# Multiplying each normalised tile with the first gate and the first up block at once, in a one-core transformer layer

## The chip, the cores and the metric

The kernel runs on one core of a Trainium2 chip. The metric is the time of one execution in microseconds (us), as the median of several runs. Its engines: TensorE (PE) multiplies, ScalarE (ACT) applies functions and copies, VectorE (DVE) works elementwise, GpSimd (POOL) does a little of both, and SyncE (SP) starts transfers. Each has its own stream of instructions, and they meet at semaphores.

## The reference

One step of one layer for 512 prompt tokens and 8 x 16 sample tokens, width 1024. What matters here are its two feed-forward parts, one ahead of the mixer and one behind it:

```python
def modulate(x, g, shift, scale):
    return rms_norm(x, g) * (1 + scale[:, None, :]) + shift[:, None, :]

def swiglu(h, w_in, w_out):
    gate, up = jnp.split(h @ w_in, 2, axis=-1)          # w_in: 1024 x (2 * 2816)
    return (jax.nn.silu(gate) * up) @ w_out

mod = ada_params(c, w_ada, b_ada)                        # adaLN: 9 rows of 1024 per sequence
x = residual(x, swiglu(modulate(x, g_norm[0], mod[:, 0], mod[:, 1]), w_ffn1_in, w_ffn1_out), ...)
# ... the mixer: mLSTM heads and differential attention ...
x = residual(x, swiglu(modulate(x, g_norm[4], mod[:, 6], mod[:, 7]), w_ffn2_in, w_ffn2_out), ...)
```

## The kernel before

All 640 tokens stay in SBUF. Every float32 product is made of three matmuls in a rounded format: each operand is split into a high part (`w_hi`, `h_t_hi`, a rounding copy on ACT) and a low part (`w_lo`, `h_t_lo`, a subtraction on DVE), and high x high, high x low and low x high are summed in PSUM. The weights come in by DMA as `w_raw`. All these matmuls are issued by one helper, `mm`, at L949, so the trace has them all on that line.

**The norm ahead of a product** (`norm(p, product)`, p = 0, 1, 2, on PE at L993, on ACT at L627, on DVE at L1564; p = 0 and 2 are ahead of the feed-forward parts). The width of 1024 is 8 tiles k of 128. For each tile PE transposes five 128 x 128 pieces of `x_norm` (L1003) into PSUM; ACT and DVE scale and shift them (`modulated`, L641, L1580, L1581); ACT makes `h_t_hi` (L634) and DVE `h_t_lo` (L1519). PE runs three tiles ahead with its transposes: in step k it transposes tile k and multiplies tile k - 3. What it multiplies with is the argument `product`.

**The feed-forward product.** The 2816 columns of the gate half and of the up half are 22 blocks of 128 each. A turn n takes gate block n and up block n. `ffn_block(s, k)` (L1010) is what tile k gives to one block: six matmuls of 320 columns (three pairs), s = 0 for gate and 1 for up. The gate block sums in PSUM banks 0 and 1, the up block in banks 2 and 3. `ffn_mm(s, n)` (L1029) is a whole block, 8 tiles, 48 matmuls. It waits for the weights (`f_hi`, `f_lo`) and for its banks (`f_silu` for gate, `f_act` for up).

**What hangs on a block.** When the gate block of turn n is complete (`f_mm[0]`), ACT applies silu (`ffn_silu`, L657). When the weight buffer is free by the same semaphore, ACT makes the high part of the next gate block's weights (`ffn_hi`, L652) and DVE the low part (`ffn_lo`, L1519). When the up block is complete (`f_mm[1]`), DVE multiplies silu and up (`ffn_act`, L1597), and the next up weights are split. There is one buffer per side, so the next weights can be split only when the block before is complete.

**The order around the change.** It is written out by hand, engine by engine. In the first norm only the first gate block is multiplied (`ffn_first`, L1018). In the first feed-forward part, each turn also computes a piece of the adaLN rows: `ada_mm` (L961, 16 matmuls of 256 columns from `w_hi` and `w_lo` of a larger buffer, split by ACT at L614 and DVE at L1519) and `ada_tr` (L975), four tiny matmuls that turn the piece after ACT copied it to `mod_rows` (L619). PE's order in a turn is gate block, `ada_mm`, up block, `ada_tr`. On ACT the order in a turn of the loop is gate `w_hi`, up `w_hi`, adaLN `w_hi`, silu, copy to `mod_rows`. The second feed-forward part has no adaLN work. Loops (`Fori`) hold turns 1 to 21; turn 0 is written out.

Of the kernel before, what the change touches and what calls it, by code (L numbers as in the profile page):

```python
# [8 lines left out]
KT = D // P  # L9
# [6 lines left out]
FT = DFF // P  # L16
# [13 lines left out]
ADA_FIRST = 2 * D // ADA_COLS // 2  # L30
# [77 lines left out]
def build(nc, i, o):  # L108

    with ExitStack() as ctx:  # L110
# [153 lines left out]
        f_hi = [sem(f"f_hi{s}") for s in range(2)]  # L264
        f_lo = [sem(f"f_lo{s}") for s in range(2)]
        f_mm = [sem(f"f_mm{s}") for s in range(2)]
# [680 lines left out]
        def _(pe):  # L947
# [62 lines left out]
            def ffn_block(s, k):  # L1010
                wh, wl = ffn_view(WH, s), ffn_view(WL, s)
                for w, h, first, last in ((wh, HTH, True, False), (wh, HTL, False, False), (wl, HTH, False, True)):
                    for a in range(2):
                        q = mm(PS[:, 2 * s + a, 0:HALF], w[:, k, :], h[:, k, a * HALF:(a + 1) * HALF],
                               k == 0 and first, k == KT - 1 and last)
                return q

            def ffn_first(n):  # L1018

                def product(k):  # L1020
                    if k == 0:
                        pe.wait_ge(f_hi[0], n + 1)
                        pe.wait_ge(f_lo[0], n + 1)
                    q = ffn_block(0, k)
                    if k == KT - 1:
                        q.then_inc(f_mm[0], 1)
                return product

            def ffn_mm(s, n):  # L1029

                pe.wait_ge(f_hi[s], n + 1)
                pe.wait_ge(f_lo[s], n + 1)
                pe.wait_ge(f_act if s else f_silu, n)
                for k in range(KT):
                    q = ffn_block(s, k)
                q.then_inc(f_mm[s], 1)
# [71 lines left out]


            norm(0, ffn_first(0))  # L1110
            def rest_of_turn(m):
                ada_mm(1, ADA_FIRST + m)
                ffn_mm(1, m)
                ada_tr(1, ADA_FIRST + m)
            rest_of_turn(0)
            with pe.Fori(1, FT) as m:
                ffn_mm(0, m)
                rest_of_turn(m)

            ffn_out(0)  # L1120
            pe.wait_ge(gate_rows, 4)
# [375 lines left out]
                    q.then_inc(g_half, 1)  # L1497
            pe.wait_ge(y_copied, 4 * NT)
            pe.wait_ge(f_silu, FT)
            norm(2, ffn_first(FT))  # L1500
            ffn_mm(1, FT)
            with pe.Fori(FT + 1, 2 * FT) as n:
                ffn_mm(0, n)
                ffn_mm(1, n)
# [625 lines left out]
```

## Time and profile before

| | |
|---|---|
| median of 3 runs | 1561.15 us (1555.73 to 1561.9) |
| span of the profiled execution | 1558.6 us |
| PE busy | 1442.8 us, 93% |
| DVE busy | 613.1 us, 39% |
| ACT busy | 534.0 us, 34% |
| mean granted PE clock | 0.944 |

The profiled execution has no time of its own beside its span, first to last instruction; the median lies 2.55 us above it. The span in 40 slices shows where PE is not full (digits are tenths of a slice, PEclk the granted clock in tenths of 2.4 GHz):

```profile
PE   3899999999999996999999578896999999999996
PEclk9899999999999997999985667997999999999998
```

A slice is 39 us. The first norm is in the second slice (51 to 69 us), the norm ahead of the mixer in the sixteenth, the norm ahead of the second feed-forward part (called the second norm below) in the twenty-eighth (1073 to 1092 us). Slices of 9 between them are the feed-forward and mixer products.

### The profile page before, as it was taken

Reading aid. Unit: us, or ns where it says so; the run is one execution under the profiler, and the core shown is the slowest. Engines: PE = TensorE matmul, PEld = TensorE weight load, DVE = VectorE, ACT = ScalarE, POOL = GpSimd, SP = SyncE. Lnnn points to the kernel's source line nnn. Section 1 sums busy time; section 2 is a strip of 40 time slices with the busy share of each in tenths; the row PEclk is TensorE's granted clock in tenths of the full one; section 3 lists DMA queues with packets and bytes.
Section 4 is the critical chain, followed back from the end, with each engine's and each line's share of the span. In section 5 each row is a group of like instructions: output and inputs, shape, how many; then the busy total and the mean of one; then the engine's idle time right before and its main releaser. Section 6 shows DMA issues by size and latency. Waiting matters only on the chain.

```text
span 1558.6 us, 22071 instructions
## 1 busy us (share of the span) xinstructions
PE 1442.8 (93%) x8396; PEld 1266.6 (81%) x8396; DVE 613.1 (39%) x929; ACT 534.0 (34%) x883; POOL 62.0 (4%) x84
## 2 busy tenths in 40 slices
PE   3899999999999996999999578896999999999996
PEld 2799999999987885988877235585999999998885
DVE  3633333333354546442523773226212221224445
ACT  6622322332344436522211435426212121223433
POOL 0000000000010000000000421300000000010000
PEclk9899999999999997999985667997999999999998
DMA  9334434434343222222230324110222222212223
GB/s 306 109 122 123 132 121 123 133 121 124 118 140 109 75 74 66 100 75 82 88 89 0 72 83 133 43 27 28 68 80 68 81 67 81 67 58 77 74 74 108
DMA packets 164901, 144.96 MB, mean 93 GB/s; under 512 B 10185, under 2 KB 139473, under 8 KB 164858
## 3 DMA queue, kind: packets, MB, share of 16 engines
q1 hardware_dynamic: 163514, 140.57, 28.7%
q0 software_dynamic: 1344, 3.81, 0.9%
q8 instruction: 27, 0.44, 0.1%
q14 instruction: 16, 0.13, 0.0%
HBM read 137.41 MB, written 6.43 MB: 92 GB/s over the span
## 4 chain that ended last, share of the span: by engine, by line
PE 87%; DVE 6%; ACT 3%; issue 2%; DMA 1%; SPq 0%; DVEq 0%; ACTq 0%
PE ps L949 84%; DVE resid L1650 1%; DVE max_den L1934 1%; PE ps L1003 1%; DMA resid<-in_x_sample 1%; PE ps L1402 1%; DVE w_lo L1519 1%; ACT probs L856 1%; DVE probs L1943 1%; ACT x_norm L591 0%; DVE y L1614 0%; ACT x_norm L596 0%; PE ps L1106 0%; ACT h_t_hi L634 0%; PE ps L1164 0%
## 5 line engine op out<-in xcount | busy, mean ns | idle before, releaser
L1519 DVE TENSOR_TENSOR w_lo<-w_raw,w_hi 128x1024 fp32r<-128x1024 f32 (+3 forms) x222 | 270.7, 1219 | 514.5 <-ACT w_hi L652 260.1
L949 PE MATMUL ps<-h_t_hi,w_hi 128*128 128x320 f32 x1408 | 325.4, 312 | 3.8 <-DVE h_t_lo L1519 2.3
L949 PE MATMUL ps<-h_t_lo,w_hi 128*128 128x320 f32 x1408 | 322.0, 310 | 0.0
L949 PE MATMUL ps<-h_t_hi,w_lo 128*128 128x320 f32 x1408 | 321.6, 310 | 0.0
L949 PEld LDWEIGHTS ps<-h_t_hi,w_hi 128*128 128x128 f32 x1408 | 234.5, 189 | 6.5 <-ACT h_t_hi L634 4.5
L949 PEld LDWEIGHTS ps<-h_t_hi,w_lo 128*128 128x128 f32 x1408 | 236.5, 188 | 0.0
L949 PEld LDWEIGHTS ps<-h_t_lo,w_hi 128*128 128x128 f32 x1408 | 236.3, 189 | 0.0
L652 ACT ACTIVATE w_hi<-w_raw 128x1024 fp32r<-128x1024 f32 x88 | 93.1, 1058 | 233.5 <-PE ps L949 233.5
L949 PE MATMUL ps<-w_hi,act_hi 128*128 128x512 f32 x440 | 172.7, 393 | 0.0
L949 PE MATMUL ps<-w_lo,act_hi 128*128 128x512 f32 x440 | 171.3, 389 | 0.0
L949 PE MATMUL ps<-w_hi,act_lo 128*128 128x512 f32 x440 | 171.3, 389 | 0.0
L949 PE MATMUL ps<-w_hi,h_t_hi 128*128 128x512 f32 (+2 forms) x360 | 135.0, 375 | 2.8 <-DVE h_t_lo L1519 1.7
L949 PE MATMUL ps<-w_hi,h_t_lo 128*128 128x512 f32 (+2 forms) x360 | 132.4, 368 | 0.0
L949 PE MATMUL ps<-w_lo,h_t_hi 128*128 128x512 f32 (+2 forms) x360 | 132.1, 367 | 0.0
L1597 DVE TENSOR_TENSOR act_t<-silu_gate,ps 128x640 f32 (+1 forms) x44 | 36.1, 822 | 191.9 <-PE ps L949 191.9
L662 ACT ACTIVATE w_hi<-w_raw 128x512 fp32r<-128x512 f32 x88 | 55.5, 631 | 160.6 <-PE ps L949 160.6
L657 ACT ACTIVATE silu_gate<-ps 128x640 f32<-128x640 f32 x44 | 31.0, 705 | 227.0 <-PE ps L949 227.0
L949 PEld LDWEIGHTS ps<-w_hi,act_hi 128*128 128x128 f32 x440 | 82.6, 188 | 17.7 <-issue 0.9
L949 PEld LDWEIGHTS ps<-w_hi,act_lo 128*128 128x128 f32 x440 | 82.6, 188 | 17.4
L949 PEld LDWEIGHTS ps<-w_lo,act_hi 128*128 128x128 f32 x440 | 82.6, 188 | 16.5
L949 PE MATMUL ps<-w_hi,c_t 128*18 128x256 f32 x288 | 72.6, 288 | 20.5 <-DVE w_lo L1519 18.3
L949 PEld LDWEIGHTS ps<-w_hi,h_t_hi 128*128 128x128 f32 x360 | 68.3, 190 | 13.4 <-ACT h_t_hi L634 1.9
(281 smaller groups left out, 1453.6 us busy)
## 6 DMA issues: line engine op xcount, KB each, us to landing
w_raw<-in_w_ffn_in SPq DMA_DIRECT2D x88, 512.0 KB, 3.8
w_raw<-in_w_ada SPq DMA_DIRECT2D x28, 1024.0 KB, 5.1
w_raw<-in_w_ffn_out SPq DMA_DIRECT2D x88, 256.0 KB, 2.6
w_raw<-in_w_in SPq DMA_DIRECT2D x10, 1024.0 KB, 5.1
w_raw_start<-in_w_ada SPq DMA_DIRECT2D x8, 1024.0 KB, 6.0
w_raw<-in_w_out SPq DMA_DIRECT2D x4, 1024.0 KB, 5.1
k_cache<-in_cache_k SPq DMA_DIRECT2D x8, 512.0 KB, 4.1
v_cache<-in_cache_v SPq DMA_DIRECT2D x8, 512.0 KB, 3.5
```

The costliest lines, as they stand in the source:

```text
L652: act.activation(WH[:, 0, s * 1024:(s + 1) * 1024], RAW[:, 0, s * 1024:(s + 1) * 1024], ACT.Copy).then_inc(f_hi[s], 1)
L657: act.activation(SIL[:, :].rearrange("p (a n) -> p a n", a=2), PS[:, 0:2, 0:HALF], ACT.Silu).then_inc(f_silu, 1)
L662: act.activation(WH[:, 0, s * 1024:s * 1024 + 512], RAW[:, 0, s * 1024:s * 1024 + 512], ACT.Copy).then_inc(k_hi[s], 1)
L856: act.activation(PR[:, n % 2, c, 0:nk], PS[:, 2 * (n % 2) + c, 0:nk], ACT.Exp, bias=MX[:, m + 2 + c:m + 3 + c], scale=SCALE, accum_out=MX[ ...
L949: return pe.matmul(out, lhsT, rhs, start=start, stop=stop)
L1003: q = pe.transpose(dst, XN[:, t, k * P:(k + 1) * P], ident)
L1402: q = pe.transpose(PS[:, 6 * (b % 2) + k, h * P:(h + 1) * P], KC[b % 3][:, k, h * P:(h + 1) * P], ident)
L1519: return dve.tensor_tensor(dst, raw, hi.bitcast(F32), ALU.subtract)
L1597: dve.tensor_tensor(ACTT[:, bass.ds(m, 1), :].rearrange("p m (a n) -> p (m a) n", a=2), SIL[:, :].rearrange("p (a n) -> p a n", a=2), PS[: ...
L1650: dve.scalar_tensor_tensor(X[:, t, :], Y[:, t, :], RS[:, 1, t:t + 1], X[:, t, :], ALU.mult, ALU.add).then_inc(x_new, 1)
L1934: link(dve.reduce_max(MX[:, m:m + 2], ps, AXX))
L1943: link(dve.tensor_scalar(p0, p0, MX[:, m + 6:m + 7], None, ALU.mult))
```

## The change

`ffn_first` now multiplies each tile with both blocks, gate and then up, and waits for both sets of weights at the first tile. The up block's own `ffn_mm(1, ...)` behind each of the two norms is gone. In the first feed-forward part turn 0 behind the norm is `ada_mm`, `ada_tr`. Ahead of the second norm PE also waits for `f_act`, since the up banks are now written in the norm. The other engines' programs are unchanged.

```diff
             def ffn_first(n):
 
                 def product(k):
-                    if k == 0:
-                        pe.wait_ge(f_hi[0], n + 1)
-                        pe.wait_ge(f_lo[0], n + 1)
-                    q = ffn_block(0, k)
-                    if k == KT - 1:
-                        q.then_inc(f_mm[0], 1)
+                    for s in range(2):
+                        if k == 0:
+                            pe.wait_ge(f_hi[s], n + 1)
+                            pe.wait_ge(f_lo[s], n + 1)
+                        q = ffn_block(s, k)
+                        if k == KT - 1:
+                            q.then_inc(f_mm[s], 1)
                 return product
...
             norm(0, ffn_first(0))
-            def rest_of_turn(m):
+            ada_mm(1, ADA_FIRST)
+            ada_tr(1, ADA_FIRST)
+            with pe.Fori(1, FT) as m:
+                ffn_mm(0, m)
                 ada_mm(1, ADA_FIRST + m)
                 ffn_mm(1, m)
                 ada_tr(1, ADA_FIRST + m)
-            rest_of_turn(0)
-            with pe.Fori(1, FT) as m:
-                ffn_mm(0, m)
-                rest_of_turn(m)
...
             pe.wait_ge(y_copied, 4 * NT)
             pe.wait_ge(f_silu, FT)
+            pe.wait_ge(f_act, FT)
             norm(2, ffn_first(FT))
-            ffn_mm(1, FT)
             with pe.Fori(FT + 1, 2 * FT) as n:
```

The order of instructions on PE in the first norm, before, from the transposes of tile 3 on (L1003 are transposes; `[waits ...]` names the semaphores; x2 are two instructions in a row):

```order
L1003 MATMUL ps<-const,x_norm 128x128 [waits v_s,v_p]
L1003 MATMUL ps<-const,x_norm 128x128 x4
L949 MATMUL ps<-h_t_hi,w_hi 128x320 [waits f_hi0,f_lo0,h_lo,h_hi]
L949 MATMUL ps<-h_t_hi,w_hi 128x320
L949 MATMUL ps<-h_t_lo,w_hi 128x320 x2
L949 MATMUL ps<-h_t_hi,w_lo 128x320 x2
L1003 MATMUL ps<-const,x_norm 128x128 [waits v_s,v_p]
```

The same place after the change:

```order
L949 MATMUL ps<-h_t_hi,w_hi 128x320 [waits f_hi0,f_lo0,h_lo,h_hi]
L949 MATMUL ps<-h_t_hi,w_hi 128x320
L949 MATMUL ps<-h_t_lo,w_hi 128x320 x2
L949 MATMUL ps<-h_t_hi,w_lo 128x320 x2
L949 MATMUL ps<-h_t_hi,w_hi 128x320 [waits f_lo1,f_hi1]
L949 MATMUL ps<-h_t_hi,w_hi 128x320
L949 MATMUL ps<-h_t_lo,w_hi 128x320 x2
L949 MATMUL ps<-h_t_hi,w_lo 128x320 x2
L1003 MATMUL ps<-const,x_norm 128x128 [waits v_s,v_p]
```

A second block, with a wait of its own at this first tile, now stands between a tile's first block and the next transposes.

PE behind the first norm, after the change: the end of `ada_mm`, `ada_tr` (mod_rows), and the loop's first gate block.

```order
L949 MATMUL ps<-w_hi,c_t 18x256
L949 MATMUL ps<-w_lo,c_t 9x256
L949 MATMUL ps<-const,mod_rows 128x9 [waits a_mod1,a_row1]
L949 MATMUL ps<-const,mod_rows 128x9
L1114 UNCONDITIONAL_BRANCH
L1114 ISA
L949 MATMUL ps<-h_t_hi,w_hi 128x320 [waits f_silu,f_lo0,f_hi0]
```

Before, the 48 matmuls of the up block stood between the last `w_lo,c_t` row and the first `mod_rows` row.

PE behind the second norm, after the change: the last tile's two blocks and the loop's first gate block.

```order
L949 MATMUL ps<-h_t_hi,w_hi 128x320 [waits h_lo,h_hi]
L949 MATMUL ps<-h_t_hi,w_hi 128x320
L949 MATMUL ps<-h_t_lo,w_hi 128x320 x2
L949 MATMUL ps<-h_t_hi,w_lo 128x320 x2
L949 MATMUL ps<-h_t_hi,w_hi 128x320 x2
L949 MATMUL ps<-h_t_lo,w_hi 128x320 x2
L949 MATMUL ps<-h_t_hi,w_lo 128x320 x2
L1502 UNCONDITIONAL_BRANCH
L1502 ISA
L949 MATMUL ps<-h_t_hi,w_hi 128x320 [waits f_silu,f_lo0,f_hi0]
```

Before, the up block's 48 matmuls stood ahead of the branch; now its last six do.

## Rows read from the trace of the kernel before

**Rows 1.** The page: busy time, and the chain that ended last.

```profile
PE 1442.8 (93%) x8396; PEld 1266.6 (81%) x8396; DVE 613.1 (39%) x929; ACT 534.0 (34%) x883; POOL 62.0 (4%) x84
...
PE ps L949 84%; DVE resid L1650 1%; DVE max_den L1934 1%; PE ps L1003 1%; DMA resid<-in_x_sample 1%; PE ps L1402 1%; DVE w_lo L1519 1%; ACT probs L856 1%; DVE probs L1943 1%; ACT x_norm L591 0%; DVE y L1614 0%; ACT x_norm L596 0%; PE ps L1106 0%; ACT h_t_hi L634 0%; PE ps L1164 0%
```

**Rows 2.** Timeline of PE, second norm: start, duration, instruction, count, [idle <-releaser].

```profile
1088.34 0.46 PE L949 MATMUL ps<-h_t_hi,w_lo 128*128 128x320 f32 x2
1088.94 0.53 PE L949 MATMUL ps<-h_t_hi,w_hi 128*128 128x320 f32 x2
...
1089.60 0.46 PE L949 MATMUL ps<-h_t_hi,w_lo 128*128 128x320 f32 x2
1090.37 0.53 PE L949 MATMUL ps<-h_t_hi,w_hi 128*128 128x320 f32 x2 [0.32 <-DVE h_t_lo L1519]
...
1092.20 0.46 PE L949 MATMUL ps<-h_t_hi,w_hi 128*128 128x320 f32 x2
...
1099.24 0.46 PE L949 MATMUL ps<-h_t_hi,w_hi 128*128 128x320 f32 x2
```

**Rows 3.** Timeline of ACT and DVE, second norm.

```profile
1079.62 1.22 DVE L1519 TENSOR_TENSOR w_lo<-w_raw,w_hi 128x1024 fp32r<-128x1024 f32 x1
...
1092.40 0.70 ACT L657 ACTIVATE silu_gate<-ps 128x640 f32<-128x640 f32 x1 [1.00 <-PE ps L949]
1093.00 1.05 ACT L652 ACTIVATE w_hi<-w_raw 128x1024 fp32r<-128x1024 f32 x1
...
1094.08 1.23 DVE L1519 TENSOR_TENSOR w_lo<-w_raw,w_hi 128x1024 fp32r<-128x1024 f32 x1 [3.12 <-ACT w_hi L652]
```

**Rows 4.** Timeline of PE, first norm and turns 0 and 1.

```profile
57.34 0.58 PE L949 MATMUL ps<-h_t_hi,w_hi 128*128 128x320 f32 x2 [1.70 <-DVE h_t_lo L1519]
...
58.79 1.27 PE L1003 MATMUL ps<-const,x_norm 128*128 128x128 f32 x5
...
68.89 0.46 PE L949 MATMUL ps<-h_t_hi,w_lo 128*128 128x320 f32 x2
71.31 0.37 PE L949 MATMUL ps<-w_hi,c_t 128*18 128x256 f32 x1 [1.96 <-issue]
...
74.68 0.49 PE L949 MATMUL ps<-h_t_hi,w_hi 128*128 128x320 f32 x2
...
82.38 0.56 PE L949 MATMUL ps<-h_t_hi,w_hi 128*128 128x320 f32 x2
...
89.53 0.28 PE L949 MATMUL ps<-w_hi,c_t 128*18 128x256 f32 x1
...
91.40 0.46 PE L949 MATMUL ps<-h_t_hi,w_hi 128*128 128x320 f32 x2
```

**Rows 5.** Timeline of ACT and DVE, first norm and turn 0.

```profile
57.69 1.22 DVE L1519 TENSOR_TENSOR w_lo<-w_raw,w_hi 128x1024 fp32r<-128x1024 f32 x1
...
68.91 2.29 DVE L1519 TENSOR_TENSOR w_lo<-w_raw,w_hi 128x2048 fp32r<-128x2048 f32 x1 [0.97 <-ACT w_hi L614]
...
74.92 0.37 ACT L619 ACTIVATE mod_rows<-ps 18x256 f32<-18x256 f32 x1 [4.02 <-PE ps L949]
75.20 1.04 ACT L652 ACTIVATE w_hi<-w_raw 128x1024 fp32r<-128x1024 f32 x1
...
76.27 1.23 DVE L1519 TENSOR_TENSOR w_lo<-w_raw,w_hi 128x1024 fp32r<-128x1024 f32 x1 [5.07 <-ACT w_hi L652]
```

**Rows 6.** Stretches: us, busy PE, PEld, DVE, ACT, POOL, PEclk, DMA share, GB/s.

```profile
57.34:61.00 3.66, 3.65 (x16) 3.51 (x17) 3.59 (x8) 2.54 (x5) 0.00 (x0) 0.55 0.51 146
...
71.30:74.60 3.30, 3.29 (x16) 2.20 (x17) 0.00 (x0) 0.00 (x0) 0.00 (x0) 0.50 0.58 193
...
618.10:620.18 2.08, 0.35 (x5) 0.14 (x2) 1.07 (x3) 2.08 (x4) 0.00 (x0) 1.00 0.32 53
620.18:624.20 4.02, 4.02 (x21) 4.02 (x22) 3.92 (x9) 2.16 (x4) 0.00 (x0) 0.59 0.60 169
...
1079.20:1084.80 5.60, 5.53 (x23) 5.47 (x24) 4.88 (x10) 3.10 (x5) 0.00 (x0) 0.50 0.60 177
```

## The prediction, made before the result was known

> **What bounds the kernel now.** I read the page's busy shares first, then its chain of waits, then the timeline of TensorE (PE), ScalarE (ACT) and VectorE (DVE) around the two places that the diff touches, and last a table of stretches with the granted clock. PE is busy 93% of the span, and matmuls of the helper at L949 make up 84% of the chain that ended last [rows 1]. So a microsecond of PE idle that goes is a microsecond saved, and one that appears is lost. ACT at 34% and DVE at 39% matter only where PE waits for them.
>
> The reader should first see how fast one block of products runs. A feed-forward block of one tile is six matmuls of 320 columns. At the full clock (the 2.4 GHz level, granted 1.00) a product of eight tiles takes 7.04 us: in the second norm the up block starts at 1092.20 and the next turn at 1099.24 [rows 2]. That is 0.147 us a matmul, 0.293 a pair, 0.88 a tile. At the low level (1.2 GHz, granted 0.50) a tile takes about 1.6 us.
>
> The second thing is how little the norm starves PE once its products run. In the first 3.66 us after the first product PE is busy 3.65, in the second norm 5.53 of the 5.60 us from 1079.2 on, with transposes and blocks in turn [rows 6]. PE waits at the last tiles only: in the second norm the pair at 1088.94 starts 0.60 us after the one before it, the pair at 1090.37 starts 0.77 us after, where 0.29 would do. That is 0.31 + 0.48 = 0.79 us, and since the first pair after a pause takes some 0.08 longer, about 0.9 us in a norm [rows 2]. This, and not the whole norm, is what a second block per tile can fill. The wait ahead of the first product (1.70 us at 57.34 [rows 4]) stays, since the first tile isn't ready sooner.
>
> **The change part by part.** PE gets no new matmul and loses none: the 48 matmuls of an up block move forward in each of the two norms. ACT, DVE, GpSimd and the DMA queue keep their order. The added wait for f_act ahead of the second norm is for turns that ended long before, and costs nothing. So each place has a gain (waits filled) and a loss: the up product stood between the gate block and the next turn, and hid a chain on ACT and DVE.
>
> *Second norm, no cover left.* Without the late waits PE ends all products 0.9 us before 1099.24, at 1098.34. The up weights' low half is done at 1079.62 + 1.22 = 1080.84 [rows 3], about when the first gate block ends, so the new wait inside the first tile costs nothing here. But the last gate block now ends only 0.88 us ahead of the last up block, at 1097.46; before it ended at 1092.20, 7.04 us ahead. From its end hangs this chain, with the distances of before [rows 2, 3]: silu 0.20 us later (1092.20 to 1092.40), the next gate weights' w_hi 0.60 after that (1093.00), w_lo 1.08 after that (1094.08), 1.23 long, and 0.11 to PE (adaLN's w_lo ends at 71.20, its product starts at 71.31 [rows 4, 5]). That is 3.22 us, so PE starts the next turn at 1100.68 and not at 1099.24: **1.44 us later**, with a gap of 2.34 us on PE that was not there. The next turn's up weights and its product of silu and up come behind this chain on ACT and DVE, but are needed only 7 us later and stay hidden.
>
> *First norm, cover kept in part.* Here the turn also has an adaLN product (16 matmuls of 256 columns) and its small transposition. Before, the last pair of the gate block starts at 68.89 and ends at 69.18; PE then sits idle until adaLN's w_lo (68.91 + 2.29 = 71.20) lets it go on at 71.31, and the loop's first turn starts at 82.38 [rows 4, 5]. After the change the products end at 69.18 + 7.04 - 0.9 + 0.2 = 75.52. The 0.2 is the new wait for the up weights' low half in the first tile: 57.69 + 1.22 + 0.11 = 59.02 against 58.79, when PE has finished the gate block. ACT and DVE go from the last transposes to adaLN's w_lo in the distances of before, and as PE's last transposes now lie 3.8 us later, that w_lo ends near 75.1, some 0.4 us before PE needs it. So the idle time of 1.96 us is filled. The adaLN product takes 1.87 us at the full clock (89.53 to 91.40 [rows 4]) and ends at 77.39. Then its copy to rows comes 0.24 us later (74.68 to 74.92), the next gate weights' w_hi 0.28 after that, their w_lo 1.07 after that, 1.23 long, 0.11 to PE [rows 5]: 2.93 us, and PE starts the loop at 80.32 and not at 82.38: **2.06 us earlier**. But a new gap of 2.93 us stands behind the adaLN product, in which only the small transposition of about 0.6 us runs. On ACT the copy waits for the adaLN product, with the next gate w_hi queued behind it; DVE's w_lo waits for that, and PE for both.
>
> *The clock.* Gaps have a second price. Each of three gaps in this trace was followed, at once or within a microsecond, by the low level: 1.70 us of idle at 57.34 (0.55 granted until 61.0), 1.96 us at 71.31 (0.50 until 74.6), and 618.1 to 620.18 with PE busy for 0.35 us of it (0.59 until 624.2) [rows 4, 6]. Behind the second of them the adaLN product took from 71.31 to 74.68, 3.37 us against 1.87: this fall costs 1.5 us. It is already in the 82.38, and the gap ahead of it vanishes; the 2.06 us include it. The two new gaps are as long or longer, so I charge a fall of 1.5 us to each. No row shows a gap at these places, so the bounds are 0, if the clock holds, and 2.8 us, if the low level stays as long as in the second norm (1079.2 to 1084.8 at 0.50, half of 5.6 us) [rows 6]. I take 1.5, from the row nearest in gap length that dense matmuls follow.
>
> The Trainium skill ("TensorE: Matmul & The Clock Gate", section "Why this matters for your kernels") blames only longer idle gaps between bursts of matmuls for a clock that drops, so by its rule both new gaps would be free. The trace doesn't agree, as the three gaps show. What it would make of the time is the second case below.
>
> **The sum.** 1.44 - 2.06 + 2 x 1.5 = **+2.4 us** on the profiled span of 1558.6 us, all of it where PE is the bound. The median of the runs is 1561.15 us, 2.55 above that span; with the same difference the forecast is 1561.15 + 2.4 = 1563.5 us, 0.15% more.
>
> **The rivals.**
> *No falls.* The new gaps pass without a change of clock: 1.44 - 2.06 = -0.6 us, 1560.5 us. For it: in the first gap the small transposition interrupts the idle time. Against it: three falls out of three.
>
> *The denser stream wins clock back.* The first norm was at the low level for most of 57.34 to 61.0, the second from 1079.2 to 1084.8 [rows 6]. If twelve matmuls a tile instead of six between the transposes brought the full clock back at once, this would give 1.7 and 2.8 us: with no falls -0.6 - 4.5 = -5.1 us, 1556 us. Against it: in both stretches PE was busy throughout already.
>
> *Slower by more than can be told from no change: the clock stays down.* One mechanism: behind a gap the low level holds on while the loop runs. The longest low level under dense work in the rows is the 5.6 us of the second norm. Twice that behind each new gap would cost 5.6 us each: -0.6 + 11.2 = +10.6 us, 1571.7 us. It decides from some 17 us of low level in all. Against it: behind 71.3 the up product and the small transposition took only 7.7 us (74.68 to 82.38 [rows 4]), so the full clock was back.
>
> *The change does less than it says.* That the up blocks move is certain from PE's order. But if adaLN's w_lo comes later than I think, each microsecond beyond 0.4 is one less of gain; with the whole 2.06 gone the sum is +4.4 us, 1565.6 us.
>
> **How the numbers follow.** Forecast (falls behind both gaps or one) 0.52; no falls 0.25; denser stream 0.08; first norm's gain lost 0.08; clock stays down 0.05; something not thought of 0.02. The bounds of the terms reach from 1556.0 (-5.1) to 1566.1 (-0.6 + 2 x 2.8 = +5.0); runs of the kernel before lie between 1555.73 and 1561.9 by themselves, so the range is 1556 to 1567.5. What a measurement of this kernel can tell from no change is about 0.5%, 7.8 us. Only the stuck clock lies beyond that, and a part of the denser stream with luck: faster 0.04, same 0.90, slower 0.06.
>
> **What the profile after would show.** Right: in both norms two blocks between transposes on PE and no wait at the last tiles; behind the second norm's last block a gap on PE of some 2.3 us, released by DVE's w_lo, and 21.4 us from the first product to the loop, where it was 19.97 (from 1079.27); behind the first norm's adaLN product a gap of near 3 us but for the small transposition, no idle time ahead of that product, and 23.0 us from the first product to the loop against 25.04; the granted clock near 0.5 behind one or both gaps. Wrong: a gap under 1 us behind the second norm (the chain is shorter than added up), PE idle ahead of the adaLN product, or a loop in which PE waits again in later turns.

## The result, and the profile after

Beside the kernel before on the same chip, the changed kernel takes 1562.89 us (median of 22 runs, 1557.99 to 1565.3) against 1558.34 us (22 runs, 1550.36 to 1564.01). The ratio is 1.0026, with a 95% interval of 1.0015 to 1.0038: slower by 4.1 us, between 2.3 and 5.9. That is a real difference, but under the 0.5% that the forecast calls "no change". Forecast were 1563.5 us and +2.4 us.

| | before | after |
|---|---|---|
| median of 22 runs, us | 1558.34 | 1562.89 |
| profiled execution, span, us | 1558.6 | 1561.4 |
| mean granted clock | 0.944 | 0.942 |
| PE busy, us | 1442.8 | 1444.8 |
| start to the first transposes of the norm ahead of the mixer, us | 613.78 | 610.98 |
| from there to the first transposes of the second norm (nothing changed), us | 459.15 | 461.72 |
| from there to the end, us | 485.67 | 488.70 |

The lower three rows cut the two spans at the same instructions of PE. So the profiled difference of +2.8 us is -2.80 in the part with the first norm, +2.57 in a middle part whose code is the same in both kernels, and +3.03 in the part with the second norm. Keep the middle one in mind: it comes back below.

The page after, busy time and chain [rows 1]: shares as before. The line that moves up most in the chain is VectorE's w_lo, now ahead of `max_den`.

```profile
PE 1444.8 (93%) x8396; PEld 1267.0 (81%) x8396; DVE 612.7 (39%) x929; ACT 533.4 (34%) x883; POOL 62.0 (4%) x84
...
PE ps L949 84%; DVE resid L1650 1%; DVE w_lo L1519 1%; DVE max_den L1934 1%; PE ps L1003 1%; DMA resid<-in_x_sample 1%; ACT probs L856 1%; PE ps L1402 1%; DVE probs L1943 1%; ACT x_norm L591 0%; DVE y L1614 0%; ACT x_norm L596 0%; PE ps L1107 0%; PE ps L1164 0%; DVE max_den L1941 0%
```

The timeline of PE after, first norm and the way into the loop [rows 4]. Columns are start, duration, engine, line, instruction, count, and in brackets the idle time ahead and who ended it.

```profile
56.74 0.53 PE L949 MATMUL ps<-h_t_hi,w_hi 128*128 128x320 f32 x2 [1.71 <-DVE h_t_lo L1519]
...
58.44 0.87 PE L949 MATMUL ps<-h_t_hi,w_hi 128*128 128x320 f32 x2 [0.32 <-DVE w_lo L1519]
...
74.99 0.28 PE L949 MATMUL ps<-w_hi,c_t 128*18 128x256 f32 x1
...
77.49 0.61 PE L949 MATMUL ps<-const,mod_rows 18*128 18x9 f32 x4 [0.46 <-ACT mod_rows L619]
79.74 0.53 PE L949 MATMUL ps<-h_t_hi,w_hi 128*128 128x320 f32 x2 [1.65 <-issue]
```

Read it from the bottom. The loop starts at 79.74 after 1.65 us of idle time, and the small transposition at 77.49 after 0.46: that is the new gap behind the adaLN product, whose last matmul starts at 76.75. Ahead of the adaLN product (74.99) there is no bracket: the 1.96 us of idle time of before are filled. At 58.44 PE waits 0.32 us for the up weights' low half. From the first product to the loop it is 79.74 - 56.74 = 23.00 us. The next fence has the chain that sets the gap's end, from ACT's and DVE's timelines of the same place [rows 5].

```profile
72.02 2.29 DVE L1519 TENSOR_TENSOR w_lo<-w_raw,w_hi 128x2048 fp32r<-128x2048 f32 x1 [0.87 <-ACT w_hi L614]
...
78.41 1.23 DVE L1519 TENSOR_TENSOR w_lo<-w_raw,w_hi 128x1024 fp32r<-128x1024 f32 x1 [4.11 <-ACT w_hi L652]
...
77.06 0.37 ACT L619 ACTIVATE mod_rows<-ps 18x256 f32<-18x256 f32 x1 [2.05 <-PE ps L949]
77.34 1.99 ACT L652 ACTIVATE w_hi<-w_raw 128x1024 fp32r<-128x1024 f32 x2
```

adaLN's w_lo ends at 72.02 + 2.29 = 74.31, before PE asks for it at 74.99. The copy to rows starts at 77.06, the gate weights' w_hi at 77.34 (two in a row), their w_lo at 78.41, and PE goes on 0.10 us after that one ends.

The second norm after, PE's timeline [rows 2], and the chain of waits cut to this stretch (start, length, what):

```profile
1079.04 0.87 PE L949 MATMUL ps<-h_t_hi,w_hi 128*128 128x320 f32 x2 [1.15 <-ACT h_t_hi L634]
...
1097.77 0.46 PE L949 MATMUL ps<-h_t_hi,w_lo 128*128 128x320 f32 x2
1100.39 0.53 PE L949 MATMUL ps<-h_t_hi,w_hi 128*128 128x320 f32 x2 [2.17 <-DVE w_lo L1519]
...
1101.97 0.73 PE L949 MATMUL ps<-h_t_hi,w_lo 128*128 128x320 f32 x2
```

```profile
1097.38 0.04 ACT silu_gate L657
...
1097.98 1.06 ACT w_hi L652
...
1099.07 1.24 DVE w_lo L1519
...
1100.39 7.63 PE ps L949 x40
```

All products end at about 1098.06 (the pair at 1097.77 with 0.29), and the loop's turn starts at 1100.39: a gap of 2.33 us that was not there, of which 2.17 are named idle behind `<-DVE w_lo`. The chain tells why in four steps: silu, w_hi, w_lo, product. From the first product to the loop it is 21.35 us, where it was 19.97. Pairs that took 0.46 take 0.73 from 1101.97 to 1105.17: the clock fell behind the gap.

The stretches with the granted clock (columns as in [rows 6]; the number ahead of the second comma is the stretch's length, PEclk the third from last):

```profile
79.74:83.10 3.36, 3.36 (x23) 3.36 (x24) 3.29 (x3) 1.81 (x1) 0.00 (x0) 1.00 0.56 158
...
1101.70:1105.30 3.60, 3.60 (x16) 3.60 (x15) 0.46 (x1) 0.00 (x0) 0.00 (x0) 0.53 0.86 249
1079.00:1084.80 5.80, 5.76 (x22) 5.61 (x23) 4.11 (x9) 2.68 (x5) 0.00 (x0) 0.50 0.59 168
...
610.98:1072.70 461.72, 405.42 (x2011) 309.26 (x2011) 196.99 (x448) 159.61 (x385) 50.82 (x62) 0.84 0.22 68
```

The clock held behind the first gap (1.00) and fell behind the second (0.53). The second norm starts at the low level (0.50 until 1084.8), as before. The last row is the middle part; the kernel before has there

```profile
613.78:1072.93 459.15, 401.01 (x2010) 307.73 (x2011) 197.50 (x448) 159.77 (x385) 50.83 (x62) 0.86 0.22 68
```

Same work (2011 and 2010 matmul records), clock 0.84 against 0.86, 2.57 us longer. The two other stretches with unchanged code hardly move: in all fourteen profiles of this document it is 514.5 to 515.2 us from the start of turn 2 to the norm ahead of the mixer, and 452.1 to 452.2 us from the second norm's second silu to the end. So whatever one profile has more than another, it has in the first norm and turn 0, in the middle part, or in the second norm.

### The profile page after: what moved, and what is told of

It is laid out like the page before. It is cut to its first block, busy times and chain, and to the rows that moved or that the text cites. A ratio compares the mean times of both kernels' runs of the same rounds, so it can differ in the third digit from the quotient of the medians.

```text
span 1561.4 us, 22072 instructions
## 1 busy us (share of the span) xinstructions
PE 1444.8 (93%) x8396; PEld 1267.0 (81%) x8396; DVE 612.7 (39%) x929; ACT 533.4 (34%) x883; POOL 62.0 (4%) x84
## 4 chain that ended last, share of the span: by engine, by line
PE 88%; DVE 6%; ACT 3%; issue 2%; DMA 1%; SPq 0%; DVEq 0%; ACTq 0%
PE ps L949 84%; DVE resid L1650 1%; DVE w_lo L1519 1%; DVE max_den L1934 1%; PE ps L1003 1%; DMA resid<-in_x_sample 1%; ACT probs L856 1%; PE ps L1402 1%; DVE probs L1943 1%; ACT x_norm L591 0%; DVE y L1614 0%; ACT x_norm L596 0%; PE ps L1107 0%; PE ps L1164 0%; DVE max_den L1941 0%
```

## The experiments

Two theories stood at the start. *Cover*: the up product hid a chain on ACT and DVE, and with the product gone the chain shows as a gap; the loss is the second norm's. *Clock*: part of the loss is not the gap itself but the low level behind it. The rivals were that the first norm's gain doesn't arrive, and that the clock is untouched. One measure serves all runs that touch the second norm: the time from its first product to ACT's second silu behind it, which takes in the norm, the gap and a whole turn of the loop. Before it is 1106.48 - 1079.27 = 27.21 us, after 1109.23 - 1079.04 = 30.19. For the first norm it is the start of the loop's turn 2, counted from the start of the span: 99.07 before, 96.39 after. Each kernel is timed beside the kernel before.

### Each half by itself

e1 against the changed kernel; `rest_of_turn` is that of before:

```diff
-            def ffn_first(n):
+            def ffn_first(n, blocks=1):
                 def product(k):
-                    for s in range(2):
+                    for s in range(blocks):
...
             norm(0, ffn_first(0))
-            ada_mm(1, ADA_FIRST)
-            ada_tr(1, ADA_FIRST)
+            rest_of_turn(0)
...
-            norm(2, ffn_first(FT))
+            norm(2, ffn_first(FT, 2))
```

> Only the second norm multiplies each tile with both blocks; the first norm is as before. Theory A (the up product was the cover of the chain silu, w_hi, w_lo behind the second norm): PE starts the loop 1.4 us later, and the fall of the clock behind the gap adds 1.5, so +2.9 us against before, more than the whole change. Rival B (the time is lost elsewhere, for instance in the first norm's new gap behind the adaLN product): 0 to +1 us.

Measured: 1.0019 (1.0002 to 1.0036), +3.0 us, between 0.3 and 5.6. PE's timeline and the clock behind the gap:

```profile
1080.47 0.87 PE L949 MATMUL ps<-h_t_hi,w_hi 128*128 128x320 f32 x2 [1.15 <-ACT h_t_hi L634]
...
1101.88 0.53 PE L949 MATMUL ps<-h_t_hi,w_hi 128*128 128x320 f32 x2 [2.16 <-DVE w_lo L1520]
```

```profile
1101.88:1107.00 5.12, 5.12 (x24) 5.12 (x25) 1.76 (x2) 0.00 (x0) 0.00 (x0) 0.67 0.65 183
```

The gap (2.16 us) and the fall behind it (0.67) are there without the first half of the change, and the measure is 30.25 us. The second half carries a loss of its own; by the timing alone it could be as small as 0.3 us.

The other half, against the changed kernel (`ffn_first` has the `blocks` of e1):

```diff
-            norm(0, ffn_first(0))
+            norm(0, ffn_first(0, 2))
...
-            pe.wait_ge(f_act, FT)
             norm(2, ffn_first(FT))
+            ffn_mm(1, FT)
```

> Only the first norm multiplies each tile with both blocks; the second norm is as before. Theory A: the loop starts 2.0 us earlier, less 0 to 1.5 us for a fall of the clock behind the gap after the adaLN product, so -2.0 to -0.5 us against before. Rival B (the whole change loses in the first norm, by its clock): +1 us or more.

Measured: 0.9998 (0.9984 to 1.0013), -0.3 us, between -2.5 and 2.0. The profile has 23.80 us from first product to loop and no fall behind the gap, and turn 2 starts at 96.83 against 99.07: a gain of 2.2 us up to there, which the timing can't tell from none. By the two medians the loss sits in the second norm, though the two intervals overlap; the first norm's part of the change is worth between a gain of 2.5 and a loss of 2.0 us. A second thing shows only when the PE rows of this run are laid beside those of the kernel before:

```profile
1080.48 0.53 PE L949 MATMUL ps<-h_t_hi,w_hi 128*128 128x320 f32 x2 [1.15 <-ACT h_t_hi L634]
...
1082.92 0.53 PE L949 MATMUL ps<-h_t_hi,w_hi 128*128 128x320 f32 x2 [0.77 <-DVE h_t_lo L1519]
```

The second norm's code is that of the kernel before, yet its first pair takes 0.53 us, not 0.87, and the next tile's pair comes after 0.77 us of waiting for `h_t_lo`, which the slow products of before had hidden. So a norm can start at either level, and which one decides what is waited for. Ten of the fourteen profiles start the second norm at the full clock; that of before is one of the four that don't. It takes 25.52 us at the full clock, 27.21 in the profile of before. My forecast had only seen the slow start.

### Filling the gaps

Matmuls whose results are not used keep PE busy while the chain runs; the chain itself stays as long.

```diff
+            def fill(bank, count):
+                for _ in range(count):
+                    mm(PS[:, bank, 0:HALF], HTH[:, 0, 0:P], HTH[:, 0, 0:HALF])
...
             norm(2, ffn_first(FT))
+            fill(6, 15)
```

> The changed kernel with 15 more matmuls of 320 columns (into an unused PSUM bank, their result is not used) behind the second norm, 2.2 us in a gap of 2.3 us, so that PE is not idle there. Theory A (the gap costs twice, by its length and by the fall of the clock behind it): the loop starts when it did, the granted clock stays at 1.00 behind it, and the time is 1.5 us below that of the changed kernel, so near +2.6 us against before where the change was +4.1. Rival C (the clock falls whatever PE does there, or the fall costs nothing): no difference from the changed kernel.

e4 fills the first gap as well:

```diff
             ada_mm(1, ADA_FIRST)
+            fill(6, 4)
             ada_tr(1, ADA_FIRST)
+            fill(6, 10)
```

> The kernel of the second gap's filling, and besides 4 and 10 such matmuls around the small transposition behind the first norm's adaLN product (2.1 us in 2.3 us of idle time). Their results are not used. Theory A: a fall also comes behind the first gap in some executions, so the median is another 0 to 1.5 us lower than with the second gap alone filled; the profiled execution of the changed kernel had no fall there. Rival C: no difference.

Measured: e3 1.0018 (1.0002 to 1.0033), +2.8 us; e4 1.0019 (1.0005 to 1.0033), +3.0 us. e3's PE timeline and clocks, then e4's clocks:

```profile
1097.81 2.36 PE L949 MATMUL ps<-h_t_hi 128*128 128x320 f32 x15
1100.14 0.53 PE L949 MATMUL ps<-h_t_hi,w_hi 128*128 128x320 f32 x2
```

```profile
1101.00:1106.00 5.00, 5.00 (x36) 5.00 (x35) 0.90 (x1) 0.00 (x0) 0.00 (x0) 1.00 0.70 207
79.86:83.90 4.04, 4.04 (x20) 4.04 (x21) 3.86 (x3) 1.91 (x1) 0.00 (x0) 0.68 0.55 148
```

```profile
79.01:83.00 3.99, 3.99 (x28) 3.99 (x28) 3.85 (x3) 1.88 (x1) 0.00 (x0) 1.00 0.53 148
1100.00:1106.00 6.00, 6.00 (x43) 6.00 (x42) 1.42 (x2) 0.00 (x0) 0.00 (x0) 1.00 0.60 175
```

Wherever the gap is filled, the clock behind it is 1.00: three places of three (how much that proves is said below). Behind e3's first gap, which is not filled, it fell (0.68), though in the changed kernel's profile the same gap did no harm. From one silu to the next e3 takes 10.32 us where the changed kernel took 11.85: a fall costs 1.53 us, and I had said 1.5. The medians don't follow, though: +2.8 and +3.0 lie within the interval of the changed kernel's own 4.1. So the profiles show the fall and its price, and the timing doesn't resolve it; both are stated, and neither is taken for the other.

### The changed kernel once more

No edit; the same kernel in another set of rounds, to see what repeats.

> The changed kernel, once more, for a second look at its gaps. Both gaps as long as before (2.1 to 2.2 us and about 2.3 us). Theory A: a fall of the clock behind the second gap again; behind the first one it comes in some executions only (profiled executions with this gap so far: two with a fall, two without). Time +2 to +4.5 us against before. Rival H (the fall behind the second gap is chance as well): no fall there.

Measured: 1.0017 (1.0003 to 1.0032), +2.7 us; median 1563.34 against 1559.63.

```profile
1077.96 0.52 PE L949 MATMUL ps<-h_t_hi,w_hi 128*128 128x320 f32 x2 [1.15 <-ACT h_t_hi L634]
...
1079.66 0.53 PE L949 MATMUL ps<-h_t_hi,w_hi 128*128 128x320 f32 x2 [0.59 <-DVE w_lo L1519]
...
1099.00 0.53 PE L949 MATMUL ps<-h_t_hi,w_hi 128*128 128x320 f32 x2 [2.17 <-DVE w_lo L1519]
```

```profile
78.98:84.00 5.02, 5.02 (x24) 5.02 (x25) 4.14 (x4) 1.78 (x1) 0.00 (x0) 0.66 0.61 175
1079.60:1082.20 2.60, 2.54 (x12) 2.52 (x13) 1.88 (x4) 0.00 (x0) 0.00 (x0) 0.61 0.43 118
1099.00:1105.00 6.00, 6.00 (x41) 6.00 (x42) 1.77 (x2) 0.00 (x0) 0.00 (x0) 1.00 0.63 175
```

The program is the same, and the clock did everything the other way round: it fell behind the first gap (0.66) and held behind the second (1.00), with the same 2.17 us of waiting. And the second norm started at the full clock. There PE finds the gate block done after 0.88 us and stands 0.59 us for the up weights' w_lo, and the low level (0.61) comes behind that. The measure is 28.36 us. Against 25.51 of a kernel with one block that also started at the full clock (e2, e6) that is +2.85; with the slow start it was 30.19 - 27.21 = +2.98. So each of the two profiles of the changed kernel has about 2.9 us of loss in the second norm, but not made of the same parts. Where the parts meet, as in e7 below, it is more.

### Shortening the chain

Here ACT rounds the next gate weights (w_hi) ahead of silu.

```diff
             norm(2, lambda k: ffn_hi(k, FT) if k < 2 else None)
+            ffn_hi(0, FT + 1)
             ffn_silu(FT)
-            with act.Fori(FT + 1, 2 * FT) as n:
+            ffn_hi(1, FT + 1)
+            ffn_silu(FT + 1)
+            with act.Fori(FT + 2, 2 * FT) as n:
```

> The changed kernel, but behind the second norm ACT makes the next gate weights' w_hi ahead of silu instead of behind it. Theory A (PE waits for the chain silu, w_hi, w_lo): the gap of 2.3 us shrinks by silu's 0.60 us to 1.7 us, and the time falls by 0.6 us against the changed kernel, by 2.1 us if the shorter gap is no longer followed by a fall of the clock. Rival E (PE waits for silu itself or for the up block's handling): the gap stays.

Measured: 1.003 (1.0011 to 1.0049), +4.7 us. ACT's timeline with DVE's w_lo, then PE's:

```profile
1094.35 1.06 ACT L652 ACTIVATE w_hi<-w_raw 128x1024 fp32r<-128x1024 f32 x1 [4.19 <-PE ps L952]
1095.42 1.28 ACT L657 ACT_TABLE_LOAD   x1
1096.72 0.70 ACT L657 ACTIVATE silu_gate<-ps 128x640 f32<-128x640 f32 x1
...
1095.44 1.23 DVE L1522 TENSOR_TENSOR w_lo<-w_raw,w_hi 128x1024 fp32r<-128x1024 f32 x1 [4.31 <-ACT w_hi L652]
```

```profile
1097.56 0.53 PE L952 MATMUL ps<-h_t_hi,w_hi 128*128 128x320 f32 x2 [2.44 <-ACT silu_gate L657]
```

A miss, and an instructive one. w_hi does start earlier, but it now stands ahead of the load of silu's table (1.28 us). That load had run at 1093.28 in the changed kernel, in time in which ACT had nothing to do; here it comes between w_hi and silu, and PE waits for silu (2.44 us idle) instead of w_lo. The gap is 2.6 us, not shorter. DVE's w_lo was done at 1096.67, 0.89 us before PE went on. What this shows of the chain is that silu is a second condition of the same start. What a shorter chain would be worth it doesn't show, since the chain did not get shorter.

### Leaving some cover

The last three up tiles stay behind the second norm; the first norm is as before. The edit is against the kernel before:

```diff
+                    if n and k < 5:
+                        if k == 0:
+                            pe.wait_ge(f_hi[1], n + 1)
+                            pe.wait_ge(f_lo[1], n + 1)
+                        ffn_block(1, k)
...
             norm(2, ffn_first(FT))
-            ffn_mm(1, FT)
+            for k in range(5, KT):
+                q = ffn_block(1, k)
+            q.then_inc(f_mm[1], 1)
```

> Only the second norm is changed: up tiles 0 to 4 are multiplied inside it, tiles 5, 6 and 7 stand behind the last gate block. Theory A (the gap is the chain of 3.22 us less the cover): three tiles cover 2.64 us, so the gap is 0.6 us and not 2.3, no fall of the clock follows it, and the time is 0.3 us below before, where the whole up block inside (second norm only) cost +3.0 us. Rival B: as that one, +3 us.

Measured: 0.9992 (0.9977 to 1.0006), -1.2 us, between -3.6 and 0.9.

```profile
1080.52 0.53 PE L949 MATMUL ps<-h_t_hi,w_hi 128*128 128x320 f32 x2 [1.36 <-ACT h_t_hi L634]
...
1082.23 0.87 PE L949 MATMUL ps<-h_t_hi,w_hi 128*128 128x320 f32 x2 [0.60 <-DVE w_lo L1527]
...
1099.02 0.46 PE L949 MATMUL ps<-h_t_hi,w_lo 128*128 128x320 f32 x2
1099.88 0.53 PE L949 MATMUL ps<-h_t_hi,w_hi 128*128 128x320 f32 x2 [0.41 <-issue]
```

The gap is 1099.88 - 1099.31 = 0.57 us, where 1.76 us more of cover should have cut 2.34 to 0.6. No fall follows it. This is the cleanest support for the cover theory: with one up tile behind the last gate block the gap is 2.33 us, with three it is 0.57, as the chain less the cover says. By the median the loss is gone. In the profile it isn't: the measure is 26.68 us, and this norm started at the full clock, so it goes beside 25.52 (e2) and not beside 27.21. That leaves a loss of 1.2 us where the theory has a gain of 0.3, and it lies in the wait at 1082.23 (0.60 us for w_lo, then 0.87 for a pair), which is still there, since the first tile still has its up block.

e12 was meant to take that last wait away by giving each up tile one step later. Against e11:

```diff
-                    if n and k < 5:
-                        if k == 0:
+                    if n and 1 <= k < 6:
+                        if k == 1:
                             pe.wait_ge(f_hi[1], n + 1)
                             pe.wait_ge(f_lo[1], n + 1)
-                        ffn_block(1, k)
+                        ffn_block(1, k - 1)
```

It should tell whether the wait or the denser stream brings the low level inside the norm.

> The version with up tiles 0 to 4 inside the second norm and three behind it, but each up tile stands one step later (up tile 0 behind gate tile 1), so PE doesn't wait for the up weights' w_lo in the first tile. Theory J (when the second norm starts at the full clock, the first gate block takes 0.88 instead of 1.6 us, PE then waits 0.6 us for that w_lo, and the clock falls behind this wait): if the profiled execution starts its products at the full clock, there is no wait of 0.6 us and no low level in the norm, and from the first product to the second silu it takes 25.2 us (25.51 of the kernels with the norm as before, less 0.9 for the late waits, plus 0.6 for the remaining gap), not 26.68 as before this edit. Rival K (the low level inside the norm comes from the denser products themselves): low again, 26 us or more.

Measured: 0.9998 (0.9981 to 1.0014), -0.3 us.

```profile
1079.21 0.87 PE L949 MATMUL ps<-h_t_hi,w_hi 128*128 128x320 f32 x2 [1.15 <-ACT h_t_hi L634]
...
1082.37 0.46 PE L949 MATMUL ps<-h_t_lo,w_hi 128*128 128x320 f32 x2
...
1097.46 0.53 PE L949 MATMUL ps<-h_t_hi,w_hi 128*128 128x320 f32 x2 [0.41 <-issue]
```

Inconclusive: this norm started at the low level (0.87 for the first pair), so the case it was made for didn't arise. The gap shows 0.41 us of idle time as in e11, and the measure 25.56 us in spite of the slow start, 1.65 less than before. Most of that isn't the edit's: the low level ended sooner, by 1082.37, where in the kernel before the same pair of the same tile was still slow, and others until 1084.8:

```profile
1082.61 0.73 PE L949 MATMUL ps<-h_t_lo,w_hi 128*128 128x320 f32 x2
```

The first up tile of e12 comes only at 1082.95, so it can't have ended it. A low start thus costs more in one execution than in another. Whether the wait or the denser stream brings the low level inside a norm that starts at the full clock stays open.

### The split that wins

Up tiles go only where PE has time: one in the norm behind gate tile 4, ahead of the late waits, and in turn 0 three before the adaLN product and four behind it. `up_part(n, tiles)` multiplies the named up tiles of turn n; with tile 0 among them it waits for the up weights first, and the last tile signals that the block is complete. Against the kernel before:

```diff
+                    if k == 4:
+                        up_part(n, range(0, 1))
...
             norm(0, ffn_first(0))
+            up_part(0, range(1, 4))
             ada_mm(1, ADA_FIRST)
+            up_part(0, range(4, KT))
             ada_tr(1, ADA_FIRST)
...
             norm(2, ffn_first(FT))
-            ffn_mm(1, FT)
+            up_part(FT, range(1, KT))
```

> Built on the kernel before. In both norms only the up block's first tile is multiplied inside, behind the gate block of tile 4, where PE waits; the other seven up tiles stand behind the gate block and keep the cover. In the first turn 0 three of them stand ahead of the adaLN product and four behind it. Theory A (the gain is the filled waits, the loss is the lost cover): second norm 0.8 us earlier without a gap; first norm 0.8 us, and 1.96 us of idle time and the 1.5 us of the fall behind it go too, so -4 to -5 us against before. Rival D (idle time on PE is worth nothing here, something else bounds the turns): 0.

Measured: 0.9951 (0.9932 to 0.9971), -7.6 us; 1548.11 us against 1556.06. PE's rows, first and second norm, and the clock of the latter:

```profile
71.03 0.28 PE L949 MATMUL ps<-w_hi,c_t 128*18 128x256 f32 x1
...
77.02 0.56 PE L949 MATMUL ps<-h_t_hi,w_hi 128*128 128x320 f32 x2
```

```profile
1071.24 0.53 PE L949 MATMUL ps<-h_t_hi,w_hi 128*128 128x320 f32 x2 [0.79 <-DVE h_t_lo L1532]
```

```profile
1068.80:1086.20 17.40, 16.61 (x117) 16.35 (x117) 10.63 (x21) 11.03 (x15) 0.00 (x0) 1.00 0.28 82
```

The adaLN product starts without waiting, the loop follows without a gap (20.53 us from the first product against 25.04; turn 2 starts 5.4 us earlier than before), and the second norm stays at 1.00 though it waits 0.79 us for `h_t_lo` at its second tile. The measure is 24.64 us, 0.87 less than a full-clock start with one block.

e9 is the same kernel again:

> The version with one up tile inside each norm and the up block split around the adaLN product, once more. Its first measurement was 0.9951 of before (0.9932 to 0.9971), -7.6 us, where its own stretches account for about -5 in the first feed-forward part and -2.5 in the second norm of the profiled execution. Theory A: -4 to -8 us again. Rival G (the first measurement was luck with the mixer's clock): under -3 us.

Measured: 0.997 (0.9953 to 0.9987), -4.7 us, between -7.3 and -2.0. The two profiles agree in the norms (20.53 and 20.51; 24.64 and 24.63), so the difference of the two medians isn't made there. Laid beside profiles that are alike, the first place gives 5.2 us (turn 2 at 93.71 against a mean of 98.9 in the four profiles with the first norm as before) and the second 0.9, and both intervals hold their sum of -6.1; what e5's median has beyond that isn't accounted for, and its profile has the shortest middle part of all. The parts apart: e6 is the split around the adaLN product alone (against the kernel before, the second norm unchanged):

```diff
             norm(0, ffn_first(0))
+            up_part(0, range(0, 4))
             ada_mm(1, ADA_FIRST)
+            up_part(0, range(4, KT))
             ada_tr(1, ADA_FIRST)
```

> Built on the kernel before; no up tile inside a norm. Only turn 0 of the first feed-forward part is reordered: four up tiles ahead of the adaLN product, four behind it. Theory A: the 1.96 us of idle time ahead of the adaLN product and the fall of the clock behind it (1.5 us) go, and the 3.5 us of up tiles behind the adaLN product hide the 2.9 us chain, so -3.5 us against before (the loop starts at 78.9 instead of 82.4). Rival D: 0.

Measured: 0.9982 (0.996 to 1.0004), -2.8 us, between -6.2 and 0.6, so the timing alone can't tell it from none. It takes 22.32 us from first product to loop, and turn 2 starts at 95.36, 3.7 us earlier than before, where 3.5 were expected. And e8 has the one tile in each norm alone, with all others behind the adaLN product (against e5):

```diff
             norm(0, ffn_first(0))
-            up_part(0, range(1, 4))
             ada_mm(1, ADA_FIRST)
-            up_part(0, range(4, KT))
+            up_part(0, range(1, KT))
```

> The kernel before with one up tile inside each norm (behind the gate block of tile 4), the other seven where the up block stood; the adaLN product stays right behind the first norm. Theory A: 0.8 us in each norm's place (in the first, PE still waits for adaLN's w_lo, but the up product behind is a tile shorter), no new gap: -1.7 us against before. Rival F (all of what the version with the split turn gained comes from the tiles inside the norms): -7 us.

Measured: 0.9982 (0.9965 to 0.9998), -2.8 us, between -5.5 and -0.3; 24.64 us in the second norm, but 25.12 to the loop in the first, where the idle time of 1.96 us ahead of the adaLN product stays. Two edits of -2.8 each, and together -7.6 and -4.7: they add up within the intervals. The version with both beats the kernel before in both measurements, and with it the changed kernel, whose intervals lie above 1.

### What the runs have in common

| profile | loop's turn 2 starts, us | clock behind first gap | second norm starts | second norm to second silu, us | clock behind second gap | middle part, us |
|---|---|---|---|---|---|---|
| before | 99.07 | no new gap | low | 27.21 | no gap | 459.15 |
| changed | 96.39 | held | low | 30.19 | fell | 461.72 |
| changed again (e10) | 97.17 | fell | full | 28.36 | held | 459.26 |
| e1 | 99.27 | no new gap | low | 30.25 | fell | 460.36 |
| e2 | 96.83 | held | full | 25.52 | no gap | 462.17 |
| e3 | 98.06 | fell | full | 28.37 | filled | 459.87 |
| e4 | 95.64 | filled, held | full | 28.33 | filled | 461.76 |
| e7 | 97.98 | fell | full | 30.17 | fell | 456.86 |
| e11 | 98.73 | no new gap | full | 26.68 | 0.57 us, held | 460.71 |
| e12 | 98.69 | no new gap | low | 25.56 | 0.57 us, held | 459.39 |
| e6 | 95.36 | no gap | full | 25.51 | no gap | 460.06 |
| e8 | 97.98 | no new gap | full | 24.64 | no gap | 461.27 |
| e5 | 93.71 | no gap | full | 24.64 | no gap | 453.74 |
| e9 | 93.95 | no gap | full | 24.63 | no gap | 457.61 |

## Why the prediction was right, and where it was not

*The bound and the size.* "No change that can be told" was given 0.90, with +2.4 us as its centre; measured are +4.1 (2.3 to 5.9) and, in the repeat, +2.7 (0.5 to 5.0). The sign and the size class hold, and the forecast lies at the low edge of the first interval. The claim was a wide one, 7.8 us either way, and that the centre came so near is partly luck, as the terms below show.

*Second norm, no cover left: right.* 21.4 us from first product to loop were forecast, 21.35 are there; a gap of 2.34, and it is 2.33. The chain of four steps taken from rows of before landed within 0.1 us, and e11 confirms it from the other side (0.57 against 0.6). The gap appeared wherever the cover was gone, in 4 profiles of 4 in which it wasn't filled (after, e1, e7, e10).

*First norm, cover kept in part: right.* 23.0 forecast, 23.00 measured. The two decimals are luck: the same code took 22.60 to 23.80 us in the five profiles with an open gap, and the code of before, 25.04 in its own profile, took 26.18, 26.06 and 25.98 in e1, e11 and e12. Counted from the start of the span, the loop starts at 79.7 in the mean of those five and at 82.3 in that of the four as before: 2.5 us earlier, where 2.06 was forecast. The adaLN product's start was forecast 18.18 us behind the first product and came 18.25 behind it; adaLN's w_lo was 0.68 us ahead of PE's need, where I had said 0.4, so the rival "first norm's gain lost" had no ground. With the falls in it the gain is smaller: turn 2 starts at 96.39, 96.83, 98.06, 97.98 and 97.17 in the five profiles with the first half of the change and an open gap (mean 97.3), and at 99.07, 99.27, 98.73 and 98.69 in the four without it (mean 98.9). That is -1.6 us, where the forecast had -2.06 + 1.5 = -0.6.

*The clock: the step that failed.* I charged 1.5 us behind each of the two gaps every time. The size is right (1.53), the rate is not: 6 of the 9 open gaps (2.1 to 2.5 us of idle time) were followed by the low level (second gap in after, e1, e7 and not in e10; first gap in e3, e7, e10 and not in after and e2). In after's own profile it was one of the two. At that rate the term is 2 x 1.5 x 2/3 = 2.0 us, not 3.0. What decides between falling and holding at the same gap of the same program, no run shows. The Trainium skill ("TensorE: Matmul & The Clock Gate", section "Why this matters for your kernels") blames only longer idle gaps for a clock that drops, and by it the rate would be none of nine. The trace doesn't agree: six of nine fell. The filled gaps, none of three, speak for the idle time as the cause, but don't prove it. With six falls in twelve places, three picked at random would show none once in eleven; and both filled gaps behind the second norm followed a start at the full clock, after which one open gap of two held as well, while both that followed a start at the low level fell.

*A wait costed at nothing: wrong where the norm starts at the full clock.* "The new wait inside the first tile costs nothing here" was worked out from a norm that started at the low level, where the gate block takes 1.6 us and w_lo comes in time. At the full clock it takes 0.88, and PE stands 0.6 us; the low level follows inside the norm. It did so in 5 profiles of 5 that started at the full clock with an up block in the first tile (e3, e4, e7, e10, e11), and in none of the five without one (e2, e5, e6, e8, e9), though those wait 0.77 to 0.79 us a tile later. So the second norm costs +2.85 us even where the clock holds behind its gap: 1.44 for the gap and 1.4 for the wait with what follows it, a term that I had put at nothing. e11 gives it as 1.5 (26.68 - 25.51, and the 0.3 of gain forecast for it). The 2.94 that I had summed for the norm (1.44 and 1.5) was nearly right in the changed kernel's two profiles, in the second by luck: in one it was the fall behind the gap, in the other the stretch behind the wait. e7 had both (30.17, or 4.7 us more than 25.51).

*What the sum leaves open.* The second norm's loss over many executions can be estimated. A full-clock start costs 2.85 without a fall, a low start 30.19 - 1.53 - 27.21 = 1.45; ten of fourteen started at the full clock, and a fall of 1.53 comes in two of three. That is about 2.0 + 0.4 + 1.0 = +3.5 us. With -1.6 for the first norm it makes an estimate of +1.9 us. The repeat's +2.7 (0.5 to 5.0) takes that in; the +4.1 (2.3 to 5.9) doesn't quite. If there is a rest, only the middle part is left for it, since the other stretches don't vary by more than 0.7 us. The middle part, which no edit touches, took anything from 453.74 to 462.17 us in the fourteen profiles, and with one profile a kernel its 8 us of spread hide a shift of 2. The means of the kernels with the first half of the change (changed, e10, e2, e3, e4, e7: 460.3) and of those without any of it (before, e1, e11, e12: 459.9) can't be told apart. A shift in how often it runs long, brought by what comes before it, would fit; nothing here shows it.

*The rivals.* No falls: refuted by the profiles (0.53, 0.66, 0.67, 0.68 behind open gaps). Denser stream: refuted for a low start, where the second norm ran at 0.50 until 1084.8 as before. Clock stays down: refuted; no low stretch behind a gap was longer than some 4 us.

## What to carry to other kernels

Before work is moved forward on the engine that bounds, follow the chain that hangs from its end: the work moved was cover, and the gap that opens is the chain's length less what is left of the cover. Behind the second norm it could be added up from the timeline of before to 0.1 us. Move only as much as fills the waits ahead (here one tile of eight, and the split around the adaLN product) and leave the rest where it hides something: the whole block moved cost 4.1 us, the measured part gained 4.7 to 7.6. And cost a new wait for both speeds of the engine, not only for the one that the profiled execution happened to have.

## What was unexpected in the hardware

- The low level behind a gap of about 2 us comes in one execution of a program and not in the next: the changed kernel's two profiles show 1.00 and 0.66 behind the first gap, 0.53 and 1.00 behind the second. Once there it cost 1.53 us under dense matmuls.
- A wait of 0.60 us was followed by the low level in 5 of 5 cases, one of 0.77 to 0.79 us a tile later in none of 5. What sets the two apart isn't settled; e12 missed its condition. In the first norm the low level came after a start at the full clock with or without an up block: behind the wait of 1.7 us ahead of its first product the clock was 0.57 or 0.58 over the next 4 us in all six such profiles, three of them with no up block in the first tile (before, e5, e9) and three with one (changed, e3, e7).
- The middle part, the same instructions in the same order, took 453.74 to 462.17 us. The longest (e2) has a granted clock of 0.85 and PE busy for 405.27 us, the shortest (e5) 0.87 and 396.18 us: PE's idle time is nearly the same (56.9 and 57.6 us), and what differs is how long the same matmuls ran. Its 8.4 us of spread go beside the 13.7 us that the runs of the kernel before span (1550.36 to 1564.01).
- A table load of ScalarE costs 1.28 us just ahead of the first function that needs it. It was free as long as ACT was idle there, and became part of the chain when another instruction was put ahead of it.
